# Moving a group of summing DMAs and nine VectorE instructions within their engines' programs, in a two-block transformer kernel

## The chip, the cores and the metric

One NeuronCore of a Trainium2 chip runs the whole program. The metric is device time in microseconds (us) of one execution. The engines are TensorE (PE), VectorE (DVE), ScalarE (ACT), GpSimd (POOL) and SyncE (SP), and 16 DMA engines move data. Each engine runs a program of its own, written out by hand, and the engines are tied together by semaphores.

## The reference

Two transformer blocks on one sequence of 512 tokens, width 1024, in float32:

```python
def first_block(x, ...):
    hn = rmsnorm(h, norm_mix_w[i]); proj = hn @ w_in[i]
    q, k, v, z, xbc, dt_raw = jnp.split(proj, SPLITS, axis=-1)
    att = chunk_band_attention(q, k, v, rel_bias[i])          # 8 heads of 64
    ssd = ssd_mixer(z, xbc, dt_raw, conv_w[i], ...)           # conv, silu, chunked state-space scan
    h = h + jnp.concatenate([att, ssd], axis=-1) @ w_out[i]
    h = h + jnp.square(jax.nn.relu(rmsnorm(h, ...) @ w_ff1[i])) @ w_ff2[i]

def second_block(x, ...):
    z = rmsnorm_2(x, ...) @ w_in[i]
    uv = jax.nn.gelu(z[..., :o1]); z_u, z_v = uv[..., :GMLP_WIDTH], uv[..., GMLP_WIDTH:]
    a = z_u * (spatial mix of layernorm(z_v) with w_s, plus bias)
    b = forgetting_attention(q, k, v, f_logit, b_f[i])        # 16 heads of 64
    x = x + (gate_a * (a @ w_branch_a) + gate_b * (b @ w_branch_b)) @ w_out
    x = x + (gelu(up half) * up half, after a depthwise conv) @ w_down
    x = x + (p @ w_ple) * jax.nn.sigmoid(rmsnorm_2(x, ...) @ w_ple_gate)
```

## The kernel before

Every product is made of three fp32r products (high times high, high times low, low times high). So each 1 MB strip of weights is loaded by SP into one of three slots (`w_raw`), copied to its rounded high part by ACT (`hi`, `hi_half`, `split_high`) and turned into its low part by DVE (`lo`, `lo_half`, `split_low`: L2378, L2605). Strips are numbered from 0 to 159 in the order of the phases: `xbc` 0 to 5, `qk` 6 to 9, `z` 10 to 13, `v`, `wo_ssd`, `wo_att` 20 and 21, `ff1_0` from 22, the feed-forward phases, `qk2a`, `v2a`, `zv`, `u` 73 to 79, `qk2b` 80 to 86, `v2b` and so on. SP loads strip s when TensorE has finished strip s - 3. PE, ACT and DVE each have the same order of phases written into their programs.

Nine phases are computed by Strassen's scheme with seven smaller products each, two of them being `u` and `qk2b` (`linear(0, ...)` and `linear(1, ...)` on PE, `linear_diff`, `linear_seventh`, `linear_11`, `linear_22`, `linear_21`, `linear_12` on DVE). Some of the seven take sums of quarters of the weights. For these two phases the sums are made in HBM: with each of the strips 5 to 12 SP also copies a quarter into the tensor `pre` (L741; four copies for `u`, which count on `copied[0]`, then four for `qk2b`, on `copied[1]`), and POOL adds to each copy another quarter by an accumulating DMA (L809, four per phase; the third and the fourth take the results of the first two and so wait for `summed`). The sums of `u` are issued before the state-space scan and those of `qk2b` after the first attention. They are used when the strips of `u` and `qk2b` are loaded, at 814 us and later.

The scan is woven into phase `z`. For each of four chunks POOL writes 4 masked tiles of decays (`affine_select`, L821) from `seg_in` tiles that ACT's queue loads, ACT takes the exponential of each (L1928), DVE multiplies two tiles at a time by the chunk's products (L2723, `mixed_ready`), and PE uses them (L943) between pieces of the `z` product. ACT issues the load of tile n + 3 once POOL is done with tile n.

At the end of the first attention comes `wo_att`, 12 matmuls for each of its 8 results, reported to the others after every second result. DVE adds each of 8 results into `x` (L2457), ACT makes its high part and square, DVE its low part and the running sum, and then the next one. The first feed-forward product waits for the first six of these adds, since they free its PSUM banks. ACT splits the next strip (22) before the first of these tiles.

In `u` DVE also makes the layer norm of `zv` (`stats`: a variance, a root on ACT, a reciprocal at L3074, then a scale and shift in place at L3078) and the eight `shift` tiles (L3092), which `spatial(0)` on PE needs after the first product of `qk2b`. PE puts product 4 of `u` into the banks that `linear_diff(0)` reads, and product 6 into those that `linear_22(0)` reads:

```python
                if i in (3, 5):
                    pe.wait_ge(u_snapped, snaps + (0 if i == 3 else 2) + h + 1)
                elif i in (4, 6):
                    pe.wait_ge(dve_evac, e0 + (0 if i == 4 else 4) + h + 1)
```

Products are numbered from 0 here, and h is one of two halves.

Of the kernel before, what the change touches and what calls it, by code (L numbers as in the profile page):

```python
# [9 lines left out]
ALU = mybir.AluOpType  # L10
# [3 lines left out]
P = 128  # L14
D = 1024
T = 512
KT = D // P
# [95 lines left out]
FIRST = {}  # L113
# [106 lines left out]
def build(nc, d, out):  # L220
    ctx = ExitStack()
    with ctx:
# [5 lines left out]
        def sb(name, shape, dt=F32, at=None):  # L228
            cols = -(-int(np.prod(shape[1:])) // 8) * 8
            off = cursor[0] if at is None else at  # L230
            if at is None:
                cursor[0] += cols
            place[name] = off
            assert base + 4 * (off + cols) <= nc.sbuf_usable_end, (name, off, cols)
            return nc.alloc_sbuf_tensor_at(name, list(shape), dt, offset=base + 4 * off).ap()

        def sem(name):
            return ctx.enter_context(nc.semaphore(name))
# [15 lines left out]
        gains = sb("gains", [P, N_GAINS, KT])  # L254
# [13 lines left out]
        stats = sb("stats", [P, 3, 8])  # L268
# [86 lines left out]
        shift = sb("shift", [P, KT, P], at=work + 11776)  # L355
# [33 lines left out]
        bank = [ctx.enter_context(nc.psum_tensor(f"bank{j}", [P, T], F32)) for j in range(8)]  # L389
# [93 lines left out]
        shift_ready = sem("shift_ready")  # L483
        zv_gelu = sem("zv_gelu")
        ln_step = sem("ln_step")
        ln_sq = sem("ln_sq")
        ln_std = sem("ln_std")
        ln_ready = sem("ln_ready")
        spatial_done = sem("spatial_done")
        mix_read = sem("mix_read")  # L490
        a_ready = sem("a_ready")
        copied, COPIED0 = [sem("copied"), gains_loaded], [16 * 4, 16 * 5]
# [108 lines left out]
        def fold_part(f, part):  # L601
            k, n = part
            return d["parts"][4 * (len(SEVEN) + f) + 2 * n + k]

        def staged_at(s):
            return u_stage[STAGE_OF[STAGED[s]]]
# [14 lines left out]
        def low_ready(s):  # L621
            return strip_split, s + 1
# [167 lines left out]
        def _(pool):  # L790
# [9 lines left out]

            pool.memset(w16, 0.0).then_inc(w16_ready, 1)

            def linear_sums(n):

                f = 2 + n
                for kind, other in enumerate((fold_part(f, (1, 1)), fold_part(f, (0, 1)), pre[0, f], pre[2, f])):
                    if kind >= 2:
                        pool.wait_ge(summed, 16 * (4 * n + kind))
                    pool.dma_start(pre[kind, f], other, accum_op=ALU.add, max_dma_last_dim=8192).then_inc(summed, 16)  # L809

            pool.wait_ge(copied[0], 16 * 4)
            linear_sums(0)

            for c in range(TT):
                for q in range(4):
                    n = 4 * c + q
# [68 lines left out]
            def clear_stage1(parity):  # L885
                r = HEAD * (1 - parity)
                for name in ("k2", "q2"):
                    pool.memset(stage1[name][parity].bitcast(F32)[r:r + HEAD, :], 0.0)
# [1 line left out]

            pool.wait_ge(unit_done, 2 * FIRST["v"] + 2)
            clear_stage1(0)
            pool.wait_ge(copied[1], 16 * 5)
            attention("1", "qk")
            linear_sums(1)

            def part_sums(g):
                for i in A_STAGE:
                    pool.wait_ge(part_loaded[A_STAGE[i]], first_count(g, i))
                    if summed_count(g, i) > 16:  # L900
                        pool.wait_ge(summed, summed_count(g, i) - 16)
                    pool.dma_start(flat(a_part[SERIES[g]][A_STAGE[i]]), part_of(A_PARTS[i][1], g), accum_op=ALU.add).then_inc(summed, 16)  # L902
# [1469 lines left out]
        def _(dve):  # L2372
            v = nc.vector

            def lo(s):
                j = s % W_SLOTS
                dve.wait_ge(hi_split, s)
                v.tensor_tensor(w_lo[j], w_raw[j], w_hi[j].bitcast(F32), ALU.subtract).then_inc(strip_split, 1)  # L2378
# [223 lines left out]
            def split_low(s):  # L2602
                j = s % W_SLOTS
                dve.wait_ge(hi_split, s)
                v.tensor_tensor(w_lo[j], staged_at(s), w_hi[j].bitcast(F32), ALU.subtract).then_inc(strip_split, 1)  # L2605
# [405 lines left out]
            split_low(FIRST["u"] + 3)  # L3011
            dve.wait_ge(ln_sq, TT)
            v.tensor_scalar(stats[:, 1, 4:8], stats[:, 0, 4:8], 1.0 / D, EPS2, ALU.mult, ALU.add).then_inc(ln_step, 1)

            def two_tiles(b):
                return bank[b][:, :].rearrange("p (e t) -> p e t", e=2)
# [19 lines left out]
            def linear_diff(f):  # L3036

                for h in range(2):
                    linear_ready(f, 2, h)
                    dve.wait_ge(u_snapped, U_SNAPPED0 + 4 * f + h + 1)  # L3040
                    v.tensor_tensor(u_diff[h], u_first[f][:, 2 * h:2 * h + 2, :], two_tiles(6 + h), ALU.subtract).then_inc(dve_evac, 1)

            def linear_seventh(f):
                dve.wait_ge(u_snapped, U_SNAPPED0 + 4 * f + 4)
                v.tensor_tensor(u_seventh, u_seventh, u_first[f], ALU.add).then_inc(u_step, 1)

            def linear_11(f):
                for h in range(2):
                    linear_ready(f, 3, h)
                    times_rstd(f, quad(linear_to[f], 0, 0, h), two_tiles(2 + h), 0, 0, 2).then_inc(dve_evac, 1)  # L3050
# [8 lines left out]
            def linear_21(f):  # L3059
                for h in range(2):  # L3060
                    linear_ready(f, 5, h)
                    v.tensor_tensor(quad(linear_to[f], 1, 0, h), two_tiles(h), u_diff[h], ALU.add).then_inc(dve_evac, 1)
                linear_scale(f, 1, 0, 8)
# [5 lines left out]
                linear_scale(f, 0, 1, 10)  # L3069

            linear_diff(0)
            split_low(FIRST["u"] + 4)
            dve.wait_ge(ln_std, 1)
            v.reciprocal(stats[:, 2, 4:8], stats[:, 2, 0:4]).then_inc(ln_step, 1)  # L3074
            dve.wait_ge(ln_step, 3)
            for t in range(TT):
                zt = zv_tok[:, t * D:(t + 1) * D]
# [3 lines left out]

            linear_seventh(0)
            split_low(FIRST["u"] + 6)
            dve.wait_ge(*low_ready(FIRST["u"] + 6))
            linear_11(0)
            linear_22(0)
            linear_scale(0, 1, 1, 6)
            split_low(FIRST["qk2b"])
            linear_21(0)
            dve.wait_ge(spatial_done, 1)  # L3090
            for g in range(KT):
                v.scalar_tensor_tensor(shift[:, g, :], bank[4 + g // 4][:, (g % 4) * P:(g % 4 + 1) * P], gains[:, 9, g:g + 1],  # L3092
                                       shift[:, g, :], ALU.mult, ALU.add).then_inc(shift_ready, 1)
            lo(FIRST["qk2b"] + 1)
            linear_12(0)

# [345 lines left out]
            n = NORMS["end2"]  # L3442
# [153 lines left out]
```

## Time and profile before

| | |
|---|---|
| median of 3 runs | 1607.32 us (1606.23 to 1607.92) |
| the profiled execution's own time | 1606.23 us |
| its span, first to last instruction | 1604.3 us |
| mean granted clock of TensorE | 0.996 of full speed |
| busy: PE, DVE, ACT, POOL | 98%, 72%, 47%, 13% of the span |

Times in the rows are microseconds from the start of the span, unless they are marked ns. A busy TensorE is not TensorE at its peak. POOL's own DMA rows show how long the issue took, not the transfer.

### The profile page before, as it was taken

The page shows a single profiled execution, that of the slowest core. Times are in us where ns is not written, and L with a number is a line of the kernel's source. Part 1 is how long each engine was busy: PE and PEld are TensorE (multiplying, and loading weights), DVE is VectorE, ACT ScalarE, POOL GpSimd, SP SyncE. Part 2 cuts the span into 40 slices and gives each one's busy share as a digit, 9 for nine tenths or more (in the row PEclk, how much of TensorE's full clock was granted, in tenths as well). Part 3 has the DMA queues.
Part 4 walks back from the last instruction along what each step waited for, and adds up shares of the span by engine and source line. Part 5 has one row for each costly group of instructions (what it writes and reads, how often), then busy time and mean ns, then how long its engine had stood idle before and what let it go on. Part 6 is the DMA issues. An engine that isn't in the chain of part 4 may idle for free.

```text
span 1604.3 us, 21775 instructions
## 1 busy us (share of the span) xinstructions
PE 1578.9 (98%) x8763; PEld 1324.8 (83%) x8763; DVE 1150.1 (72%) x1538; ACT 749.7 (47%) x1041; POOL 206.4 (13%) x281
## 2 busy tenths in 40 slices
PE   9999999989999999999999999999999999999998
PEld 7877787778888888877789987899888888888887
DVE  7755788668475766756778768578777866878857
ACT  6524475544252523524676256554344433443544
POOL 0002035200000000004710156000000000000000
PEclk9999999999999999999999999999999999999999
DMA  5495264594656546773134321244448347344321
GB/s 192 158 263 204 88 235 158 127 262 117 234 126 229 139 132 169 210 254 127 53 134 156 132 79 54 105 158 158 158 157 262 105 132 240 101 145 157 105 105 54
DMA packets 38164, 247.65 MB, mean 154 GB/s; under 512 B 5104, under 2 KB 7600, under 8 KB 12080
## 3 DMA queue, kind: packets, MB, share of 16 engines
q1 hardware_dynamic: 27728, 193.76, 32.3%
q0 software_dynamic: 5472, 39.85, 12.8%
q10 hardware_dynamic: 4864, 12.66, 2.2%
q8 instruction: 69, 1.13, 0.3%
q14 instruction: 31, 0.25, 0.1%
HBM read 235.73 MB, written 44.07 MB: 174 GB/s over the span
## 4 chain that ended last, share of the span: by engine, by line
PE 80%; DVE 8%; issue 4%; ACT 3%; DMA 2%; POOL 2%; ACTq 0%; DVEq 0%; POOLq 0%
PE bank L966 15%; PE bank L967 15%; PE bank L968 15%; PE bank L1388 3%; PE bank L1389 3%; PE bank L1390 3%; PE bank L1014 2%; PE bank L1016 2%; PE bank L1015 2%; PE bank L1493 2%; PE bank L1558 2%; PE bank L1557 2%; PE bank L1556 2%; PE bank L1494 2%; PE bank L1495 2%
## 5 line engine op out<-in xcount | busy, mean ns | idle before, releaser
L966 PE MATMUL bank<-a_hi,w_hi 128*128 128x512 f32 x968 | 382.0, 395 | 4.4 <-DVE x L2457 4.4
L968 PE MATMUL bank<-a_hi,w_lo 128*128 128x512 f32 x968 | 377.9, 390 | 0.0
L967 PE MATMUL bank<-a_lo,w_hi 128*128 128x512 f32 x968 | 377.7, 390 | 0.0
L2378 DVE TENSOR_TENSOR w_lo<-w_raw,w_hi 128x2048 fp32r<-128x2048 f32 x82 | 187.8, 2292 | 66.3 <-ACT w_hi L1683 66.1
L1683 ACT ACTIVATE w_hi<-w_raw 128x2048 fp32r<-128x2048 f32 x84 | 160.3, 1908 | 152.4 <-DMA w_raw<-in_strips 125.9
L966 PEld LDWEIGHTS bank<-a_hi,w_hi 128*128 128x128 f32 x968 | 182.3, 188 | 42.3 <-issue 5.9
L968 PEld LDWEIGHTS bank<-a_hi,w_lo 128*128 128x128 f32 x968 | 182.3, 188 | 38.6
L967 PEld LDWEIGHTS bank<-a_lo,w_hi 128*128 128x128 f32 x968 | 182.4, 188 | 35.7
L1388 PE MATMUL bank<-w_hi,t_hi 128*128 128x512 f32 x280 | 109.3, 390 | 0.1
L1390 PE MATMUL bank<-w_hi,t_lo 128*128 128x512 f32 x280 | 109.0, 389 | 0.0
L1389 PE MATMUL bank<-w_lo,t_hi 128*128 128x512 f32 x280 | 108.9, 389 | 0.0
L902 POOL DMA_DIRECT2D a_part<-in_parts x20 | 17.1, 853 | 619.5 <-DMA a_part<-in_parts 412.7
L1014 PE MATMUL bank<-w_hi,a_hi 128*128 128x512 f32 x224 | 91.3, 408 | 0.0
L2272 ACT ACTIVATE up_c<-up_pad,conv_w 128x512 f32<-128x512 f32 x44 | 35.8, 816 | 116.3 <-DVE up_pad L2449 116.3
L1015 PE MATMUL bank<-w_lo,a_hi 128*128 128x512 f32 x224 | 87.9, 392 | 0.0
L1016 PE MATMUL bank<-w_hi,a_lo 128*128 128x512 f32 x224 | 87.9, 392 | 0.0
L966 PE MATMUL bank<-b_hi,w_hi 128*128 128x512 f32 x176 | 68.8, 391 | 0.7 <-DVE b_lo L3372 0.4
L967 PE MATMUL bank<-b_lo,w_hi 128*128 128x512 f32 x176 | 68.5, 389 | 0.0
L968 PE MATMUL bank<-b_hi,w_lo 128*128 128x512 f32 x176 | 68.5, 389 | 0.0
L3356 DVE SCALAR_TENSOR_TENSOR up_c<-up_pad,conv_w,up_c 128x512 f32<-128x512 f32 x88 | 65.8, 748 | 1.8 <-ACT up_c L2272 0.3
L2449 DVE TENSOR_TENSOR up_pad<-bank,rstd 128x512 f32<-128x512 f32 x44 | 30.3, 691 | 49.4 <-PE bank L968 49.4
L2816 DVE TENSOR_TENSOR w_lo<-a_part,w_hi 128x2048 fp32r<-128x2048 f32 x25 | 57.2, 2287 | 10.7 <-ACT w_hi L2000 10.7
(446 smaller groups left out, 3446.4 us busy)
## 6 DMA issues: line engine op xcount, KB each, us to landing
w_raw<-in_strips SPq DMA_DIRECT2D x91, 1024.0 KB, 4.8
a_part<-in_parts SPq DMA_DIRECT2D x25, 1024.0 KB, 7.3
a_part<-in_parts POOLq DMA_DIRECT2D x20, 1024.0 KB, 8.9
pre<-in_parts POOLq DMA_DIRECT2D x8, 1024.0 KB, 9.5
pre<-pre POOLq DMA_DIRECT2D x8, 1024.0 KB, 9.8
fold_raw<-pre SPq DMA_DIRECT2D x8, 1024.0 KB, 4.8
fold_raw<-in_parts SPq DMA_DIRECT2D x6, 1024.0 KB, 5.8
spare<-in_parts SPq DMA_DIRECT2D x5, 1024.0 KB, 15.1
```

The costliest lines, as they stand in the source:

```text
L966: mm(ps[:, :], w_hi[slot][:, k, cols], hi[:, k, :], start=(k == 0), stop=False)
L967: mm(ps[:, :], w_hi[slot][:, k, cols], lo[:, k, :], start=False, stop=False)
L968: return mm(ps[:, :], w_lo[slot][:, k, cols], hi[:, k, :], start=False, stop=(k == kt - 1))
L1014: mm(bank[j][:, :], hi[:, q, tok], w_hi4[slot][:, k, :], start=(q == 0), stop=False)
L1015: mm(bank[j][:, :], hi[:, q, tok], w_lo4[slot][:, k, :], start=False, stop=False)
L1016: return mm(bank[j][:, :], lo[:, q, tok], w_hi4[slot][:, k, :], start=False, stop=(q == KT - 1))
L1388: mm(ps[:, :], hi[:, k, tok], w_hi4[slot][:, k, :], start=(first and k == 0), stop=False)
L1389: mm(ps[:, :], hi[:, k, tok], w_lo4[slot][:, k, :], start=False, stop=False)
L1390: last = mm(ps[:, :], lo[:, k, tok], w_hi4[slot][:, k, :], start=False, stop=(end and k == W4 - 1))
L1683: run(w_hi[j], w_raw[j], ACT.Copy).then_inc(hi_split, 1)
L2378: v.tensor_tensor(w_lo[j], w_raw[j], w_hi[j].bitcast(F32), ALU.subtract).then_inc(strip_split, 1)
L3356: v.scalar_tensor_tensor(up_c[q], up_pad[q][:, j:j + T], flat[:, at * (CONV2 + 1) + j:at * (CONV2 + 1) + j + 1], up_c[q], ALU.mult, ALU.ad ...
```

## The change

Two edits. On POOL the four sums for `qk2b`, with their waits, move from behind the first attention to a place right behind the four sums for `u`, in front of the selects of the scan. `linear_sums` becomes a loop. On DVE the reciprocal of the layer norm moves from behind `linear_diff(0)` and `split_low(u + 4)` to a place ahead of `linear_diff(0)` (`split_low(u + 4)` comes with it), and the eight `shift` instructions, with their wait, move from behind `linear_21(0)` to a place ahead of `linear_11(0)`.

```diff
             pool.memset(w16, 0.0).then_inc(w16_ready, 1)
 
-            def linear_sums(n):
-
-                f = 2 + n
+            for n, f in enumerate((2, 3)):
+                pool.wait_ge(copied[n], 16 * (4, 5)[n])
                 for kind, other in enumerate((fold_part(f, (1, 1)), fold_part(f, (0, 1)), pre[0, f], pre[2, f])):
                     if kind >= 2:
                         pool.wait_ge(summed, 16 * (4 * n + kind))
                     pool.dma_start(pre[kind, f], other, accum_op=ALU.add, max_dma_last_dim=8192).then_inc(summed, 16)
-
-            pool.wait_ge(copied[0], 16 * 4)
-            linear_sums(0)
 
             for c in range(TT):
                 for q in range(4):
...
             pool.wait_ge(unit_done, 2 * FIRST["v"] + 2)
             clear_stage1(0)
-            pool.wait_ge(copied[1], 16 * 5)
             attention("1", "qk")
-            linear_sums(1)
-
...
             split_low(FIRST["u"] + 3)
             dve.wait_ge(ln_sq, TT)
             v.tensor_scalar(stats[:, 1, 4:8], stats[:, 0, 4:8], 1.0 / D, EPS2, ALU.mult, ALU.add).then_inc(ln_step, 1)
+            split_low(FIRST["u"] + 4)
+            dve.wait_ge(ln_std, 1)
+            v.reciprocal(stats[:, 2, 4:8], stats[:, 2, 0:4]).then_inc(ln_step, 1)
...
             linear_diff(0)
-            split_low(FIRST["u"] + 4)
-            dve.wait_ge(ln_std, 1)
-            v.reciprocal(stats[:, 2, 4:8], stats[:, 2, 0:4]).then_inc(ln_step, 1)
             dve.wait_ge(ln_step, 3)
...
             linear_seventh(0)
             split_low(FIRST["u"] + 6)
+            dve.wait_ge(spatial_done, 1)
+            for g in range(KT):
+                v.scalar_tensor_tensor(shift[:, g, :], bank[4 + g // 4][:, (g % 4) * P:(g % 4 + 1) * P], gains[:, 9, g:g + 1],
+                                       shift[:, g, :], ALU.mult, ALU.add).then_inc(shift_ready, 1)
             dve.wait_ge(*low_ready(FIRST["u"] + 6))
             linear_11(0)
             linear_22(0)
             linear_scale(0, 1, 1, 6)
             split_low(FIRST["qk2b"])
             linear_21(0)
-            dve.wait_ge(spatial_done, 1)
-            for g in range(KT):
-                v.scalar_tensor_tensor(shift[:, g, :], bank[4 + g // 4][:, (g % 4) * P:(g % 4 + 1) * P], gains[:, 9, g:g + 1],
-                                       shift[:, g, :], ALU.mult, ALU.add).then_inc(shift_ready, 1)
             lo(FIRST["qk2b"] + 1)
             linear_12(0)
```

`copied[1]` is the semaphore `gains_loaded`, which one earlier load has raised by 16, hence the 5.

## Rows read from the trace of the kernel before

**Rows 1.** The page, part 1: busy time, share and instructions of each engine.

```profile
PE 1578.9 (98%) x8763; PEld 1324.8 (83%) x8763; DVE 1150.1 (72%) x1538; ACT 749.7 (47%) x1041; POOL 206.4 (13%) x281
```

**Rows 2.** Waits view of PE: what waited for what; us in total, times, longest.

```profile
PE bank L966 <- DVE x L2457: 4.4, 1, 4.4
PE bank L943 <- DVE decay L2723: 3.9, 2, 3.6
...
PE bank L1364 <- DVE b_lo L2609: 0.7, 1, 0.7
```

**Rows 3.** Windows: length, busy PE, PEld, DVE, ACT, POOL; clock, DMA share, GB/s.

```profile
135.00:145.00 10.00, 6.45 (x138) 4.58 (x138) 5.21 (x6) 6.13 (x14) 3.32 (x5) 0.83 0.34 113
850.00:880.00 30.00, 30.00 (x254) 30.00 (x253) 26.76 (x30) 15.94 (x13) 0.00 (x0) 1.00 0.47 176
```

**Rows 4.** Chain that ended last, 120 to 150 us: start, us, what.

```profile
130.28 2.68 POOL decay L821
...
134.64 1.35 ACTq L1912
...
138.69 1.12 PE bank L943 x64
```

**Rows 5.** Timeline of SP: start, us, queue, line.

```profile
128.28 0.49 SPq L741 DMA_DIRECT2D pre<-in_parts  x1
```

**Rows 6.** DMA view, issues of 127.5 to 129 us: us from issue to landing.

```profile
pre<-in_parts SPq DMA_DIRECT2D x1, 9.5
```

**Rows 7.** Timeline of POOL; in brackets the idle time before and its releaser.

```profile
86.88 1.91 POOL L809 DMA_DIRECT2D pre<-in_parts  x2 [83.55 <-DMA pre<-in_parts]
102.70 0.81 POOL L809 DMA_DIRECT2D pre<-pre  x1 [13.92 <-DMA pre<-in_parts]
113.13 0.81 POOL L809 DMA_DIRECT2D pre<-pre  x1 [9.62 <-DMA pre<-pre]
...
161.58 0.64 POOL L821 TENSOR_SCALAR_AFFINE_SELECT decay<-seg_in 128x512 f32<-128x512 f32 x1 [3.28 <-PE bank L1314]
...
299.69 1.70 POOL L809 DMA_DIRECT2D pre<-in_parts  x2 [0.30 <-POOL score L848]
315.18 0.81 POOL L809 DMA_DIRECT2D pre<-pre  x1 [13.78 <-DMA pre<-in_parts]
323.60 0.81 POOL L809 DMA_DIRECT2D pre<-pre  x1 [7.61 <-DMA pre<-pre]
```

**Rows 8.** The page, part 6: DMA issues, KB each, median us to landing.

```profile
w_raw<-in_strips SPq DMA_DIRECT2D x91, 1024.0 KB, 4.8
```

**Rows 9.** Chain that ended last, 302 to 340 us.

```profile
304.83 10.67 DMA w_raw<-in_strips
315.53 1.92 ACT w_hi L1683
...
332.94 0.76 PE bank L966
333.70 0.43 PE bank L967
...
337.87 0.23 PE bank L968
```

**Rows 10.** Timeline of DVE: the first add into `x` of `wo_att`.

```profile
312.28 0.69 DVE L2457 TENSOR_TENSOR x<-x,bank 128x512 f32<-128x512 f32 x1 [2.65 <-PE bank L1366]
```

**Rows 11.** Timeline of DVE in phase `u`.

```profile
843.72 1.29 DVE L3041 TENSOR_TENSOR u_diff<-u_first,bank 128x512 f32<-128x512 f32 x2
845.33 2.30 DVE L2605 TENSOR_TENSOR w_lo<-u_stage,w_hi 128x2048 fp32r<-128x2048 f32 x1 [0.32 <-ACT w_hi L1790]
...
857.51 1.28 DVE L3057 TENSOR_TENSOR u_t<-bank,u_seventh 128x512 f32<-128x512 f32 x2
...
864.63 2.15 DVE L3092 SCALAR_TENSOR_TENSOR shift<-bank,gains,shift 128x128 f32<-128x128 f32 x8
```

**Rows 12.** Timeline of SP: the load that waits for product 5 of `u`.

```profile
859.83 0.33 SPq L738 DMA_DIRECT2D w_raw<-pre  x1
```

## The prediction

> **What bounds the kernel now.** I read the page's busy line first [rows 1]: TensorE is busy 98% of the span, so a gain can come only from the few gaps it has, and a stall that reaches it is paid nearly in full. Then the waits view for TensorE [rows 2]. The two longest single waits in it are 4.4 us for the add into `x` (L2457) and 3.6 us for the masked decay (L2723). So I asked of each edit: does it lie in one of these two gaps, or can it open a new one? The windows view [rows 3] places the decay's gap in 135 to 145 us (busy 6.45 of 10), shows that the granted clock falls there (0.83 on average, so it spends part of the stretch at its lower level), and shows that TensorE has no gap at 850 to 880 us, where the VectorE edits lie. The chain of waits [rows 4] says what this gap waits for: a load of `seg_in`, the select on POOL at 130.28, the exponential on ACT, the product on DVE, and TensorE again at 138.69. The POOL select heads that chain, and the change puts other work in front of exactly this instruction.
>
> **Part one: the POOL edit.** The change removes four summing DMAs (`linear_sums(1)`) from behind attention 1, at 299.69 to 324.4 us, and puts them, with their waits, in front of the first select. What POOL then does before that select:
>
> 1. Wait for `copied[1]` at 80, that is for the fourth copy of the second set, which SP issues with strip 12. It is issued at 128.28 [rows 5] and lands 9.5 us later [rows 6]: 137.8. SP issues it when TensorE is done with strip 9, before any of the stalled work, so the program cannot lock up, and the copy cannot come earlier either. It could land a microsecond sooner, since later `seg_in` loads are held back.
> 2. Issue two sums and wait for both, as the third takes their result. From the first issue to the third the trace has 15.8 us (86.88 to 102.70) and 15.5 us (299.69 to 315.18) [rows 7]. A strip load ran inside both stretches. A load alone lands in 4.8 us [rows 8] and the start of it costs no bandwidth, so I take 3 us off, an estimate: 12.6. Bounds 12 and 15.8.
> 3. Third sum, then wait: 10.4 us (102.70 to 113.13) or 8.4 us (315.18 to 323.60) [rows 7]. The quieter one is nearer to a stalled core with no strip load in flight: 8.2. Bounds 7 and 10.4.
> 4. Issue of the fourth, 0.81 us [rows 7]. Nobody on POOL waits for its end.
>
> The select starts at 137.8 + 12.6 + 8.2 + 0.9 = 159.5 us instead of 130.28. From the select to TensorE it was 8.41 us (130.28 to 138.69) [rows 4]. Of that the select took 2.68 us, beside a DVE subtraction; a later one of this shape, at 161.58, takes 0.64 [rows 7]. In the changed kernel DVE has nothing to do at that moment, so I take 2.0 off: 6.4. Bounds: 8.4, or 5.1 if ACT's 1.35 us at its DMA issue [rows 4] goes too. TensorE restarts at 165.9, which is 27.2 us later. With all low ends (137.8 - 1 + 12 + 7 + 0.8 + 5.1 = 161.7) it is 23.0 later, with all high ones (137.8 + 15.8 + 10.4 + 0.9 + 8.4 = 173.3) 34.6. Behind the select queue all sixteen selects, on which ACT's exponentials, DVE's products and TensorE's `z` pieces wait. SP's strips wait for TensorE, so nothing runs ahead. The fourth sum now competes with the fourth `seg_in` load: 0.5 us more (0 to 2). The clock falls in the old gap as well [rows 3], so its price is already in the kernel.
>
> The Trainium skill (PSUM — Partial Sum Buffer, Engine vs sequencer instructions) calls the queues of ScalarE, VectorE and GpSimdE strict FIFO, a rule that speaks against this edit: by it the selects stay behind the waits and the 27.2 us stand; if a ready select could pass them, that term would be 0. No row of before decides it, since there the selects never stood behind a wait for a copy. Of the 2.68 us, SBUF — State Buffer (Who interferes with whom) in the Trainium skill says that a DVE instruction with two SBUF inputs contends with a GpSimd one that reads SBUF; by that rule 0.64 is right and without it the term would be 2.0 longer, and the trace agrees (2.68 against 0.64).
>
> **What the removal gives back.** The second gap, TensorE's 4.4 us up to 332.94 [rows 2, 9], goes back along the chain to a strip load issued at 304.83 that took 10.67 us [rows 9] instead of 4.8 [rows 8]. The two sums of 299.69 were in flight with it. ACT splits that strip (315.53, 1.92 us) before it may touch `x`, although the first add had been done since 312.97 [rows 10]. Without the sums the load lands at about 309.7, the split ends at 311.6, and ACT starts on `x` at 313.05, not 317.45: 4.4 us sooner. The third add then waits a little for its product: TensorE ends this stage at 328.5, and its second pair of results is out two pairs, of 24 matmuls at 0.23 us each [rows 9], before that, at 317.5, against 317.2 on the shortened chain. That leaves 3.9 us, with a remaining gap of about 0.6. The clock comes back too: from 332.94 to 337.70 eleven matmuls went at 0.43 us instead of 0.23 [rows 9], 4.7 us for 2.5. A gap of 0.6 us should not cost that (the one of 0.7 us ahead of L1364 [rows 2] is followed by matmuls 0.23 us apart), so 2.2 more. In all 6.1 us back. Bounds: 0, if the load is slow for another reason, and 6.6.
>
> **Part two: the DVE edits.** They neither add nor remove an instruction.
> - The reciprocal goes ahead of `linear_diff(0)`. It needs the ACT root and stands behind `split_low(u+4)`, which waits for ACT until 845.33 and ends at 847.6 [rows 11]. Until now `linear_diff(0)` (843.72, 1.29 us) filled that hole. Now the hole is idle and `linear_diff` runs at 847.7: everything behind is 1.2 us later.
> - The eight `shift` instructions (2.15 us at 864.63) go ahead of `linear_11(0)`, before which there is no hole: 2.1 us more.
>
> So `linear_22(0)`, at 857.51 [rows 11], starts at 860.8 and its first half is out at 861.5. Product 6 of `u` uses that bank. TensorE is done with product 5 at 859.83, where SP issues the load that waits for it [rows 12], and goes on at once now. It would start at 861.6 or a little later: a new stall of 2.0 us. After that the lags are covered: `split_low(qk2b)` ends at 865.6 against a need at 867.4, and `lo(qk2b+1)` at 873.3 against about 873.9. Nothing is gained, since TensorE has no gap here [rows 3]. Bounds 0.5 and 4, the upper end with a fall of the clock.
>
> **Sum.** 27.2 + 0.5 - 6.1 + 2.0 = 23.6 us. Span 1604.3 + 23.6 = 1627.9. The profiled execution's own time is 1.9 us above its span: 1629.8. The median of the runs is 1.1 above that execution: 1630.9, so 1631.
>
> **Rivals.**
> - *The stall comes, but nothing is given back.* The late strip load might be slow without the sums. Against it: its landing was 10.67 where the median is 4.8, and it began 5 us after them. 1631 + 6 = 1637.
> - *A longer stall*: the sums run at the pace of the loaded stretches, the select chain at its old one, and the `u` stall lowers the clock: 34.6 + 2 - 6.1 + 4 = 34.5, so 1642.
> - *The other side: the selects are not held.* If they could start as before, what is left is -6.1 + 2.0: 1603. It decides if the first select starts less than some 4 us later than 130.28, that is before 134.4. The copy alone lands at 137.8, so it takes a queue that lets a ready select pass. Nothing in the profile speaks for that.
> - *The change does nothing measurable*: stall and return would have to cancel, which needs a stall of about 4 us, and step 1 alone is 7.5.
>
> **How the numbers follow.** Forecast (stall with return) 0.80; no return 0.10; longer stall 0.06; selects not held 0.03; cancelling 0.01. A change of 0.2% is 3.2 us, about what a measurement here can tell from none. Slower: 0.96; same: 0.01; faster: 0.03. The low end of the range is the low stall with the full return, 23.0 - 6.6 + 0.5 = 17, or 1624; I go to 1622, because the pair of sums was never seen alone. The high end takes in the case without return and most of the longer stall: 1641.
>
> **What would show it.** In the changed profile: POOL sums at about 138 and 150 and the first select near 159, released by a DMA of `pre` and not by `seg_in`; a TensorE gap of some 30 us ahead of L943 that starts at 135; the strip load of the `wo_att` stage landing in some 5 us and TensorE's wait for L2457 under 1.5; a new wait of 1 to 2 us on DVE `u_t` ahead of product 6 of `u`. I am wrong if the first select starts near 130, if the pair of sums is much faster alone than 12 us, or if the gap at 330 us stays.

## The result, and the profile after

The changed kernel takes 1632.52 us (median of 4 runs, 1631.70 to 1632.92); the kernel before took 1607.08 us beside it (median of 4). The ratio is 1.0157, with a 95% interval of 1.0140 to 1.0175: 1.6% slower. The profiled execution took 1633.04 us, with a span of 1631.1.

The waits view of TensorE comes first, as it did for the kernel before [rows 2]: us in total, times, longest.

```profile
PE bank L936 <- DVE decay L2716: 32.0, 3, 29.1
...
PE bank L1486 <- DVE u_t L3053: 1.1, 1, 1.1
...
PE bank L959 <- DVE x L2450: 0.6, 1, 0.6
...
PE bank L1486 <- DVE u_diff L3037: 0.3, 1, 0.3
```

Three things moved. The wait for the decay rose from 3.9 to 32.0 us, the wait for the add into `x` fell from 4.4 to 0.6, and two small waits for `u` appeared. POOL's timeline over the stall (most lines are 1 to 7 lower in this kernel: L817 is the select, L808 the sums):

```profile
137.24 1.64 POOL L808 DMA_DIRECT2D pre<-in_parts  x2 [23.47 <-DMA pre<-in_parts]
150.14 0.81 POOL L808 DMA_DIRECT2D pre<-pre  x1 [11.25 <-DMA pre<-in_parts]
158.07 0.81 POOL L808 DMA_DIRECT2D pre<-pre  x1 [7.13 <-DMA pre<-pre]
158.61 2.09 POOL L817 TENSOR_SCALAR_AFFINE_SELECT decay<-seg_in 128x512 f32<-128x512 f32 x3
167.53 1.93 POOL L817 TENSOR_SCALAR_AFFINE_SELECT decay<-seg_in 128x512 f32<-128x512 f32 x3 [6.82 <-DMA seg_in<-cum_kept]
```

The first select no longer waits for its own data but stands behind the sums, 28.3 us later than at 130.28 [rows 4]. The fourth select then waits 6.82 us for a load of `seg_in`. The chain that ended last has the same story (its `issue` of 7.12 us is POOL's wait for the third sum), with a second link that I had not drawn, from the reload of `seg_in` on:

```profile
127.75 9.20 DMA pre<-in_parts
...
137.77 12.09 DMA pre<-in_parts
...
150.94 7.12 issue
...
158.61 0.94 POOL decay L817
159.57 7.82 DMA seg_in<-cum_kept
...
171.15 1.93 PE bank L936 x64
```

On TensorE this gives two gaps, and a clock that stays low through both. Its timeline:

```profile
163.76 1.94 PE L936 MATMUL bank<-x_dt,decay 128*32 128x64 f32 x64 [29.15 <-DVE decay L2716]
...
167.93 0.63 PE L1009 MATMUL bank<-w_hi,a_lo 128*128 128x512 f32 x1
171.15 1.93 PE L936 MATMUL bank<-x_dt,decay 128*32 128x64 f32 x64 [2.60 <-DVE decay L2716]
...
176.95 0.39 PE L1008 MATMUL bank<-w_lo,a_hi 128*128 128x512 f32 x1
```

And the windows view (the last three columns are granted clock, DMA share and GB/s):

```profile
164.00:170.00 6.00, 4.56 (x70) 3.28 (x62) 0.12 (x1) 1.43 (x5) 1.90 (x3) 0.50 0.67 186
170.00:175.00 5.00, 3.85 (x67) 2.65 (x68) 3.52 (x4) 2.22 (x2) 0.64 (x1) 0.50 0.06 22
175.00:180.00 5.00, 5.00 (x18) 3.37 (x17) 3.13 (x4) 0.25 (x1) 0.00 (x0) 0.82 0.01 3
850.00:880.00 30.00, 29.63 (x234) 28.09 (x234) 21.95 (x21) 26.39 (x33) 0.00 (x0) 1.00 0.45 177
```

A clock of 0.50 is the lower level, 1.2 GHz; the row of 850 to 880 us lies in phase `u`, where it stays at 1.00. From TensorE's restart to the second matmul of the next strip it took 13.2 us (163.76 to 176.95); before, the same work took 7.2 us (138.69 to 145.87). So the first restart is 25.1 us late, and 6.0 more are lost behind it: 31.1 in all. SP's load for strip 22 confirms the sum: 304.83 before [rows 9], 335.89 now.

That load is where the return shows. It now lands in 4.8 us, not 10.67 (DMA view of 335.5 to 337 us), and TensorE waits 0.6 us, with the matmuls behind it 0.23 us apart:

```profile
w_raw<-in_strips SPq DMA_DIRECT2D x1, 1024.0 KB, 4.8
```

```profile
360.16 0.47 PE L959 MATMUL bank<-a_hi,w_hi 128*128 128x512 f32 x1 [0.61 <-DVE x L2450]
360.47 0.40 PE L960 MATMUL bank<-a_lo,w_hi 128*128 128x512 f32 x1
360.70 0.40 PE L961 MATMUL bank<-a_hi,w_lo 128*128 128x512 f32 x1
```

The first of TensorE's row-sum matmuls (the `sum_hi` times ones) behind this stage comes at 371.17 us where it came at 346.12: 25.1 us late. So 6.0 of the 31.1 came back. VectorE's timeline in phase `u`, against [rows 11]:

```profile
870.43 2.29 DVE L2598 TENSOR_TENSOR w_lo<-u_stage,w_hi 128x2048 fp32r<-128x2048 f32 x1 [1.63 <-ACT w_hi L1783]
...
872.85 1.29 DVE L3037 TENSOR_TENSOR u_diff<-u_first,bank 128x512 f32<-128x512 f32 x2
...
882.48 2.16 DVE L3079 SCALAR_TENSOR_TENSOR shift<-bank,gains,shift 128x128 f32<-128x128 f32 x8
...
885.74 1.29 DVE L3053 TENSOR_TENSOR u_t<-bank,u_seventh 128x512 f32<-128x512 f32 x2
```

The hole ahead of `split_low(u+4)` is now idle (1.63 us) and `u_diff` stands behind it; the shifts stand in front of the `u_t` pair. TensorE waits 0.3 and 1.1 us for them. The span ends 26.8 us later.

### The profile page after: what moved, and what is told of

The parts are those of the page before. It is cut to its first block, busy times and chain, and to the rows that moved or that the text cites. A ratio compares the mean times of both kernels' runs of the same rounds, so it can differ in the third digit from the quotient of the medians.

```text
span 1631.1 us, 21774 instructions
## 1 busy us (share of the span) xinstructions
PE 1580.2 (97%) x8763; PEld 1325.5 (81%) x8763; DVE 1149.6 (70%) x1538; ACT 749.7 (46%) x1041; POOL 203.2 (12%) x281
## 3 DMA queue, kind: packets, MB, share of 16 engines
q0 software_dynamic: 5472, 39.85, 12.6%
## 4 chain that ended last, share of the span: by engine, by line
PE 79%; DVE 9%; ACT 4%; issue 3%; DMA 2%; POOL 2%; DVEq 0%; ACTq 0%; POOLq 0%; SPq 0%
PE bank L959 15%; PE bank L961 15%; PE bank L960 15%; PE bank L1381 3%; PE bank L1383 3%; PE bank L1382 3%; PE bank L1007 2%; PE bank L1009 2%; PE bank L1008 2%; PE bank L1551 2%; PE bank L1550 2%; PE bank L1549 2%; DMA pre<-in_parts 1%; PE bank L967 1%; PE bank L1486 1%
```

## The experiments

Twelve kernels ran, in three groups. The kernel before took 1608.04, 1608.31 and 1607.79 us beside them. It varied from 1604.0 to 1610.8 us over these runs, and part of that may be the scan itself, as the last section says.

**1. The POOL edit alone.**

```
-            pool.wait_ge(copied[1], 16 * 5)      # ahead of attention 1
-            linear_sums(1)                       # behind it
             linear_sums(0)
+            pool.wait_ge(copied[1], 16 * 5)
+            linear_sums(1)
```

> Only the POOL edit is made, DVE keeps its old order. My theory: the stall at the scan and the return behind the first attention are both POOL's, so the time is that of the whole change less the 1.4 us that TensorE waits in phase u: about 1631 us, +24 to +25 against before; TensorE has its gap of some 29 us at 135 us, the strip load of wo_att lands in about 4.8 us. Rival (the DVE edits carry part of the loss, by what they do to ACT and the loads of phase u): below 1629 us. Rival (the DVE edits cost nothing): 1632.5 us.

Measured: 1630.69 us (1630.20 to 1631.73), ratio 1.0142 [1.0128, 1.0155]. The waits view of TensorE:

```profile
PE bank L943 <- DVE decay L2723: 31.6, 3, 28.9
```

The POOL edit carries nearly the whole loss. Against the kernel before beside it that is 22.7 us, a little less than the 24 to 25 that I expected. The changed kernel's median is 1.8 us above this one, close to the 1.4 us that the two small waits for `u` add up to, though the two were not run side by side.

**2. The VectorE edits alone** (the reciprocal and the eight shifts moved, `linear_sums` as before).

> Only the DVE edits are made, POOL keeps its old order. My theory: a wait of 1 to 2 us ahead of product 6 of phase u and nothing else: 1608.3 to 1609.1 us against 1607.1, no change at 135 us or 330 us. Rival (the wait is absorbed later, or was made by the POOL edit): 1607.1 us, no difference. Rival (the old order left hidden slack): faster than 1607 us.

Measured: 1609.00 us (1605.60 to 1610.73), ratio 1.0005 [0.9996, 1.0013]: not told from no change. The profile shows the cost all the same, as it does in the changed kernel:

```profile
PE bank L1493 <- DVE u_t L3060: 1.1, 1, 1.1
...
PE bank L1493 <- DVE u_diff L3044: 0.3, 1, 0.3
```

**3 and 4. Each of the two alone.** First the reciprocal:

```
             v.tensor_scalar(stats[:, 1, 4:8], ...).then_inc(ln_step, 1)
+            split_low(FIRST["u"] + 4)
+            dve.wait_ge(ln_std, 1)
+            v.reciprocal(stats[:, 2, 4:8], stats[:, 2, 0:4]).then_inc(ln_step, 1)
```

> Only the reciprocal goes ahead of linear_diff(0); all else as before. Theory (step of the prediction): linear_diff runs 1.2 us later, which TensorE sees, if at all, as a wait of 0.2 to 0.4 us for u_diff, as in the changed kernel, and the wait ahead of product 6 is 0 to 0.2 us, since the eight shift instructions are not in front of it. Rival: the reciprocal alone makes the wait for u_t of 1.1 us. The whole time cannot tell either from no change: 1604 to 1611.

```profile
PE bank L1493 <- DVE u_diff L3044: 0.3, 1, 0.3
```

Then the shifts:

```
             split_low(FIRST["u"] + 6)
+            dve.wait_ge(spatial_done, 1)
+            for g in range(KT):
+                v.scalar_tensor_tensor(shift[:, g, :], ...).then_inc(shift_ready, 1)
             dve.wait_ge(*low_ready(FIRST["u"] + 6))
```

> Only the eight shift instructions go ahead of linear_11(0); all else as before. Theory: linear_22(0) runs 2.1 us later, of which product 6 sees about 1.1 us less what the reciprocal adds in the changed kernel: a wait for u_t of 0.5 to 1.1 us, none for u_diff. Rival: the shift instructions are hidden, and the wait for u_t comes from the reciprocal: 0 to 0.2 us. The whole time cannot tell either from no change: 1604 to 1611.

```profile
PE bank L1493 <- DVE u_t L3057: 0.5, 1, 0.5
```

Single runs, 1607.67 and 1609.97 us, which say nothing; the waits do. The reciprocal makes the 0.3 us wait for `u_diff` and the shifts the wait for `u_t`: 0.5 us alone, 1.1 together with the reciprocal. In the kernel before, the first of the `u_t` pair of 857.51 is out at some 858.2, 1.6 us ahead of TensorE's need at 859.83 [rows 12]; the shifts (2.16 us) use that up first.

**5. Only the wait in front.** `pool.wait_ge(copied[1], 16 * 5)` ahead of the first select, the sums behind attention 1 as before.

> Only the wait for the second set of copies stands ahead of the selects, all four sums stay behind the first attention; DVE as before. Not one byte moves at another place by order of the program. Queue theory: the first select starts at 137.3, TensorE restarts at 143 to 145 instead of 138.7, nothing is given back at 330 us: 1611 to 1614 us. Rival (a wait on POOL is passed by ready selects, or the sums alone make the loss): 1607 us.

Measured: 1610.18 us (1608.55 to 1611.46), ratio 1.0015 [1.0006, 1.0025]. The first select comes at 137.07, behind the copy. TensorE's waits and its restart:

```profile
PE bank L943 <- DVE decay L2723: 7.2, 2, 6.9
PE bank L966 <- DVE x L2457: 4.7, 1, 4.7
```

```profile
141.92 1.93 PE L943 MATMUL bank<-x_dt,decay 128*32 128x64 f32 x64 [6.92 <-DVE decay L2723]
...
148.99 0.40 PE L1015 MATMUL bank<-w_lo,a_hi 128*128 128x512 f32 x1
```

TensorE restarts 3.2 us later than before (141.92 for 138.69), and the median is 1.9 us up; the interval of the ratio spans 1 to 4 us. Both are less than I expected (143 to 145, and 1611 to 1614 in all). The gap at 330 us is there, because the sums are. There is no second gap of note (0.3 us), and restart to next strip takes 7.1 us.

**6. The wait and the first two sums in front**, the third and fourth behind attention 1.

> The wait for the copies and the first two sums of qk2b stand ahead of the scan's selects, the third and fourth sums with their waits stay behind the first attention; DVE as before. Queue theory: the first select starts at 137.3 plus the issue of two DMAs, near 139 us instead of 158.6; TensorE restarts 6 us later, at 145, plus up to 3 us because the sums compete with seg_in loads; at 300 us one sum at a time still meets the strip load, so only a part of the 6 us comes back: 1611 to 1617 us. Rival (the sums' traffic makes the stall): near 1625 us or more.

Measured: 1615.32 us (1613.38 to 1615.95), ratio 1.0044 [1.0029, 1.0058]. POOL issues the pair and goes straight on to the selects, at 138.97. The loads of `seg_in` that the first selects set free (DMA view of 138.5 to 141.5 us) and TensorE's second restart:

```profile
seg_in<-cum_kept ACTq DMA_DIRECT2D x3, 256.0 KB, 12.9
```

```profile
155.63 1.93 PE L945 MATMUL bank<-x_dt,decay 128*32 128x64 f32 x64 [6.41 <-DVE decay L2725]
```

With two sums beside them these loads take 12.9 us, and the second gap is 6.4 us. This kernel also narrows what hurt strip 22's load in the kernel before. Here the third and fourth sum run beside it, from 314.66 and 322.57 us, one after the other, and it lands in 5.5 us (DMA view of 311 to 330 us) with a wait of 0.6 us for `x`. Before, the pair ran beside it, and it took 10.67 [rows 9]. I had expected that single sums would still cost a part of the return there; the whole of it came.

**7. Three sums in front, the fourth behind the selects.**

> The POOL edit with three of the sums ahead of the selects and the fourth behind the scan; DVE as before. In the changed kernel TensorE restarts at 163.8 and then waits 2.6 us more at 168.5, for a seg_in load that took 7.8 us while the fourth sum ran, and its clock stays at the lower level until about 177. Theory (the fourth sum slows that load): the load lands in 4 to 5.5 us, the second gap is below 0.5 us, and 2.5 to 4 us are saved against the POOL edit alone: 1627 to 1629 us. Rival (the load is late since it is issued late, the fourth sum is nothing to it): 1631 us with the gap still there.

Measured: 1623.68 us (1622.31 to 1624.37), ratio 1.0096 [1.0081, 1.0112]. Selects start at 151.83, 6.9 us before those of experiment 1, and the median is 7.0 us lower, though the two were not run side by side: this is about the price of the wait for the third sum. The expected 1627 to 1629 missed, and as a test of the fourth sum it failed, because now the third is in flight when the selects start: the loads take 7.8 us, and the second gap is 2.5 us.

**8. All four in front, and a wait for the fourth.**

```
             linear_sums(1)
+            pool.wait_ge(summed, 16 * 8)
```

> The POOL edit of the change alone, and one more wait ahead of the first select: for the fourth sum, so that no sum is in flight when the selects start. Open is why TensorE stops a second time (2.2 us at 170.87 in the kernel with the POOL edit alone) and stays at its lower clock level until 175.5. Theory: the load of seg_in that the first select sets free is slowed by the fourth sum, which runs beside it. Then the first select comes at about 166.4 (the fourth sum takes 7.9 us like the third), TensorE restarts at 171.5, there is no second gap, and TensorE is back at its upper level some 3 us after the restart, as in the kernel in which only the wait was moved; the next strip's first product comes 7.1 us after the restart (178.6, against 176.6), so the whole is only 2 us longer than the POOL edit alone: 1632.7. Rival: the second gap and the long stretch at the lower level belong to a stall of this length, whatever is in flight. Then both stay, 12.8 us from the restart to the next strip's first product, and the whole is 7.7 us longer: 1638.4.

Measured: 1633.15 us (1631.92 to 1634.74), ratio 1.0157 [1.0143, 1.0171]. POOL's timeline, the landing of the freed loads (DMA view of 165.5 to 168.2 us) and TensorE's timeline:

```profile
165.66 1.80 POOL L824 TENSOR_SCALAR_AFFINE_SELECT decay<-seg_in 128x512 f32<-128x512 f32 x3 [7.13 <-DMA pre<-pre]
169.53 0.64 POOL L824 TENSOR_SCALAR_AFFINE_SELECT decay<-seg_in 128x512 f32<-128x512 f32 x1 [2.07 <-DMA seg_in<-cum_kept]
```

```profile
seg_in<-cum_kept ACTq DMA_DIRECT2D x3, 256.0 KB, 3.2
```

```profile
170.52 1.94 PE L944 MATMUL bank<-x_dt,decay 128*32 128x64 f32 x64 [35.29 <-DVE decay L2724]
...
177.78 0.40 PE L1016 MATMUL bank<-w_lo,a_hi 128*128 128x512 f32 x1
```

The gap is longer than in any other kernel, yet there is one gap only, and restart to next strip takes 7.3 us. The rival, that a long stall brings these losses with it, is out: it wanted 12.8 us and 1638.4. A sum in flight beside the reloads makes the second gap. With none, the loads land in 3.6 us (experiment 5) or 3.2 (this one); with one, in 7.6 to 7.9 (experiments 1 and 7, the changed kernel); with two, in 12.9. Against experiment 1 the whole is only 2.5 us longer, although TensorE restarts 6.7 us later: the missing second gap and the clock give most of it back.

**9. The second set behind the scan**, just ahead of attention 1 and with its wait there.

> The four sums of qk2b stand behind the scan's sixteen selects and in front of the first attention, where POOL idles from 188 to 210 us; DVE as before. My theory (the loss is made by what is queued behind the sums, the return by the sums leaving the DMA engines alone at 300 us): no stall, full return of 6 us, 1601 us, up to 2 us more if the sums end after 210 us and hold the attention's first copies. Rival (the sums cost the same wherever they run): 1607 us or slower. Rival (the strip load at 305 us is slow for another reason): 1607 us with a landing near 10 us.

Measured: 1606.73 us (1605.03 to 1609.20), ratio 0.9998 [0.9989, 1.0006]: the expected gain did not come. The wait at 330 us is gone (0.6 us), but the sums are issued from 187.63 to 215.26 us, beside the strip loads and ahead of POOL's work for attention 1. Waits of TensorE, and the strip loads issued from 185 to 222 us (before: 4.9):

```profile
PE bank L1015 <- ACT z_tok L1819: 2.4, 1, 2.4
...
PE bank L1171 <- DVE vs L2499: 0.8, 1, 0.8
```

```profile
w_raw<-in_strips SPq DMA_DIRECT2D x3, 1024.0 KB, 7.0
```

POOL is held as well: it stands in the waits for the sums until 215.26 us and begins attention 1 at 216.14 instead of 210.08, and the chain that ended last there runs through the sums. The last score of attention 1 is 4.8 us later (303.51 for 298.70). The return is real and is spent again 100 us earlier; how much of that is the slower loads and how much POOL's queue was not tried.

**10. The second set later**, held by one more wait until TensorE is done with the first strip of `wo_att` (320.84 us).

> As before, but the four sums behind the first attention also wait until TensorE is done with the first strip of wo_att, near 317 us, when the strip load of 305 us has landed; DVE as before. Theory (the return comes from that one load not meeting the sums): the load lands in about 4.8 us, TensorE's wait of 4.4 us for the adds shrinks to about 0.6, and 4 to 6 us come back: 1601 to 1603 us. Rival (the sums do the same harm to the loads of 317 and 328 us): 1605 us or more, with a new wait there.

Measured: 1607.05 us (1605.69 to 1610.25), ratio 0.9996 [0.9986, 1.0006]. The strip load at 305 us is left alone and the wait for `x` is 0.6 us, but the fourth sum now lands at 360.8 us, POOL's first `a_part` load leaves at 361.32 instead of 339.01, and a new wait of about the same size stands in for the old one, as the rival had it:

```profile
PE bank L1389 <- DVE w_lo L2817: 4.1, 2, 3.3
```

**11. The second set inside the scan**, where its data is there and POOL has idle time: the pair behind the first four selects, the third sum behind the next four, the fourth behind the third four.

```
             for c in range(TT):
...
+                if c == 0:
+                    pool.wait_ge(copied[1], 16 * 5)
+                    linear_sums(1, (0, 1))
+                elif c < 3:
+                    linear_sums(1, (c + 1,))
```

> The same four DMAs run within the scan, but in places where their waits are over when POOL comes to them: the first two behind the selects of chunk 0, the third behind chunk 1, the fourth behind chunk 2. Theory that POOL's queue makes the stall: selects keep their times within 1 or 2 us, and with the return of 6 us the time is 1601 to 1604 us. Rival (the stall is contention: four sums beside the scan's seg_in loads starve the selects of data): a large part of the 31 us stays, so 1610 to 1630 us.

Measured: 1600.72 us (1600.29 to 1602.63), ratio 0.9956 [0.9943, 0.9970]: faster than both kernels, by 7.3 us against before, and 0.3 us below the 1601 to 1604 that I expected. Where from: the wait for `x` is 0.6 us, a return of 6.0 us, and the first gap is 5.4 us instead of 3.6. The profiled spans differ by 4.8 (1599.5 and 1604.3), and the medians by 2.5 more, since the profiled execution of before is one of its shorter ones. POOL's timeline:

```profile
136.69 1.81 POOL L822 TENSOR_SCALAR_AFFINE_SELECT decay<-seg_in 128x512 f32<-128x512 f32 x3 [5.96 <-DMA seg_in<-cum_kept]
138.44 1.64 POOL L810 DMA_DIRECT2D pre<-in_parts  x2
...
154.59 0.64 POOL L822 TENSOR_SCALAR_AFFINE_SELECT decay<-seg_in 128x512 f32<-128x512 f32 x1 [8.23 <-DMA seg_in<-cum_kept]
155.17 0.82 POOL L810 DMA_DIRECT2D pre<-pre  x1
```

No sum is preceded by a wait: the copy has landed when POOL comes to the pair, and each pair or sum has a group of selects to run under. The three reloads behind the first selects are issued at 137.35 to 138.53, ahead of the pair or with it, and land in 3.7 us; with the pair issued at 137.91 and the first of them at 140.23 they took 12.9 (experiment 6).

**12. The same, each a group later.**

> Like the kernel with the second set of sums inside the scan, but each a chunk of selects later: the pair behind the second group of four selects, the third sum behind the third group, the fourth behind the last. Theory: the pair no longer runs beside the seg_in loads of the second group, so TensorE's gap at 140 us, 5.4 us in the kernel with the pair behind the first group, is back at before's 3.6 us, and the return at 330 us stays: 1599, against 1600.7. Rival: the sums run longer into attention 1 and delay its start as in the kernel with all four behind the scan (4.8 us there): 1603 to 1606.

Measured: 1605.21 us (1602.08 to 1607.92), ratio 0.9983 [0.9974, 0.9992]. My theory missed, and the time is that of the rival (1603 to 1606). The gap at 140 us is 6.8 us with no sum near it (the first three `seg_in` loads took 10.1 us, see the last section), so the pair was not what made it longer in experiment 11; experiments 3 and 4, unchanged here, have 5.6 and 5.7 us. The new loss is the wait for `z_tok`. The larger of its two parts comes not from the fourth sum but from the pair, issued at 155.88 us just ahead of a strip load that then takes 13.63 us where it took 5.1 before (chain that ended last, and TensorE's timeline):

```profile
157.69 13.63 DMA w_raw<-in_strips
```

```profile
173.89 0.50 PE L1018 MATMUL bank<-w_hi,a_hi 128*128 128x512 f32 x1 [1.68 <-ACT z_tok L1822]
...
207.06 0.50 PE L1018 MATMUL bank<-w_hi,a_hi 128*128 128x512 f32 x1 [0.45 <-ACT z_tok L1822]
```

In experiment 11 the third sum alone ran beside that strip load, which took 11.5 us, and TensorE did not wait. The fourth sum leaves at 192.73 here, in the stage that experiment 9 disturbed, and goes with the wait of 0.45 us.

## Why the prediction was right, and where it was not

The sign, the mechanism and the size held: 1631 predicted (1622 to 1641), 1632.52 measured. By the steps of the sum, in the profiled execution 26.8 us against 23.6:

- **The copy and the sums.** Landed at 136.96, not 137.8; first to third issue 12.9 us, not 12.6; third to fourth 7.9, not 8.2. First select at 158.61, predicted 159.5. Each within a microsecond. Experiments 5 and 7 show two of the links by themselves: the copy alone holds the select to 137.07, and without the wait for the third sum 7.0 us are gone.
- **Select to TensorE.** 5.15 us, where I took 6.4 of a range of 5.1 to 8.4. The select took 0.94 us and ACT's DMA issue 0.33 instead of 1.35: I took off the one and should have taken off both, which was my lower bound. The Trainium skill, SBUF — State Buffer (Who interferes with whom), has it that a DVE instruction with two SBUF inputs contends with a GpSimd one that reads SBUF; the trace agrees (0.94 us with DVE idle and 0.62 in experiment 5, against 2.68 beside the subtraction).
- **The fourth sum and the clock: the step that failed.** I gave 0.5 us (0 to 2) for the fourth sum beside a load of `seg_in`, and wrote that the clock's price "is already in the kernel". Together they cost 6.0 us. The freed loads took 7.9 us, TensorE stopped again for 2.60 us after 4.8 us of work, and its clock stayed at the lower level until past 175 us, where the kernel before and experiments 5 and 8 were back at the upper one within 4 us of their restart. Experiment 8 shows that the sum in flight is the cause of the gap and what follows it: without it, 7.3 us instead of 13.2. Of the 6.0 us, 2.6 are the gap, 0.9 slower matmuls ahead of it and 2.5 slower matmuls behind it. Why the clock was still low 4.8 us after the restart, when the second gap had not begun, stays open.
- **Total stall**: 31.1 us instead of 27.7. The two misses go in opposite directions: 2.1 us early at the first restart, 5.5 late behind it.
- **The return.** 6.0 us, predicted 6.1: 3.8 less wait, and 2.2 for the clock by what is left. TensorE waits 0.6 us there in all eight kernels in which the pair is not in flight with strip 22's load (experiments 1 and 6 to 12), and 4.5 to 4.7 us in the four in which it is (2 to 5). The rival without a return is out.
- **VectorE.** Waits of 1.4 us, predicted 2.0. I placed all of it ahead of product 6; 0.3 of it is ahead of product 4, where `u_diff` is late, and so product 5 ends later too. The start of product 6 was predicted well: 861.6, and in experiment 2, counted from the same load of SP (841.01 before, 843.50 there), it is 863.96 - 2.49 = 861.5. But 861.6 is 1.8 us behind 859.83, not 2.0: the term was rounded up. The clock stays at 1.00 (windows of 850 to 880 and 880 to 890 us), so the upper bound's fall of the clock did not come.
- **Rivals.** A ready select did not pass the waits in POOL's queue. In the changed kernel the first load of `seg_in` leaves at 125.61 us and takes 3.4 (the third of the three has landed by 134.6), so the first select had its data at 129.0 and ran at 158.61. The Trainium skill, PSUM — Partial Sum Buffer (Engine vs sequencer instructions), has these queues strictly in order; the trace agrees (29.6 us between data and select).

The total error is smaller than that of its terms for two reasons. First, misses of opposite sign: the profiled span grew by 26.8 us, 3.2 more than the sum, which is 3.4 too little stall, 0.1 too much return and 0.3 elsewhere, less 0.6 for VectorE. Second, which executions were profiled: the medians differ by only 25.4 (1632.52 and 1607.08), because the profiled execution of before was the shortest of its runs and that of after the longest. That this left 1.5 us in the end is luck, not precision.

## What to carry to other kernels

A wait for a DMA in POOL's queue held all that stood behind it, so put a chain of dependent DMAs where its first input has long landed and where the same engine has other ready work between the links; here the place with both, between groups of selects, gave 0.44%, while in front it cost 1.4% and behind it nothing was gained. Before pulling transfers forward out of a disturbed load, list which loads they will then lie beside: inside `wo_att` the whole gain went to another load, and behind the scan to other loads and to POOL's own queue. After a stall, look for a second one: the first work that restarts sets loads free, and what is in flight then makes them late. Here that cost 2.6 us of gap and 3.4 us of slower matmuls.

## What the runs showed of the hardware

- **Small loads beside summing DMAs.** A 256 KB load of `seg_in` took 3.2 to 3.6 us alone, 7.6 to 7.9 when one summing DMA of 1 MB had been issued some 1.5 us before it, and 12.9 with two (experiment 6 alone): 4 to 5 us more for each, over six kernels. These are medians of the three reloads. Issued ahead of the sums or with them it took 3.7 (experiment 11).
- **The summing DMAs alone.** In the stalled stretch, with next to nothing beside them, a pair took 12.1 us (137.77 to 149.86), and a single one landed 7.6 to 7.8 us after its issue (experiments 1 and 8 and the changed kernel).
- **The clock after a stall.** After gaps of 3.6, 6.9 and 35.3 us, with no further one behind them, TensorE's matmuls were 0.23 us apart again some 3 to 4 us after the restart. In the kernels with a second gap (2.2 to 6.4 us: experiments 1, 6 and 7 and the changed kernel; first gaps of 9.5 to 29.2 us) they were still 0.43 us apart when it began, and it took 12.0 to 16.5 us to the second matmul of the next strip. So it is not the length of the first gap alone; what decides was not shown.
- **The unchanged scan varies.** In kernels that are the same up to this point, the three `seg_in` loads issued from about 126.5 us on land in 4.6 to 10.1 us (medians of the three). TensorE's waits for the decay go with it: 3.8 to 5.3 us in all where the loads took 4.6 to 5.9, and 5.4 to 6.8 where they took 8.6 to 10.1. If the kernel before varies the same way, that is some 2 us of its spread. SP's strip and copy are issued within 2 us of these loads. The order of issue does not decide it by itself: in experiment 11 the second load left at 126.97 us, ahead of the strip's at 127.73, and took 9.6 us, and in experiment 2 it left 0.5 us ahead of the strip's and took 4.9.
